# A two-layer RWKV-7 and GLA trunk on eight cores: the four engines' lists of a recurrent step in another order

### What is the reference?

```python
def step(s, inp):
    r_t, w_t, k_t, kk_t, a_t, v_t = inp
    s_kk = jnp.einsum('zbhvk,zbhk->zbhv', s, kk_t)
    s = (s * w_t[..., None, :] - s_kk[..., :, None] * (kk_t * a_t)[..., None, :]
         + v_t[..., :, None] * k_t[..., None, :])
    return s, jnp.einsum('zbhvk,zbhk->zbhv', s, r_t)
```

### Which lines change?

The functions that hold several groups are cut: `pe_level` into `pe_lv` and `pe_lt`, `pe_sck` into itself and `pe_n0`, `pe_so` into itself and `pe_oo`, `dve_cum` into `dve_sig` and `dve_scan`, `dve_b2` into itself and `dve_pr`, `pool_opnd` into `pool_ff`, `pool_ro`, `pool_ko` and `pool_ao`, and inline parts of the steps get functions of their own with the same waits. The four lists of a step are then written in another order: z0 of chunk i + 1 now stands at the end of step i, scores scb are those of chunk i + 3 instead of i + 2, the bonus is that of n in the same step instead of n - 1, and its copy on DVE is too. Where `ro` was the last of POOL's operand products, `ao` now is, and the two waits for the last one follow. Steps begin at -3 instead of -2, and the prologue makes four units instead of five. Buffers, banks, instructions and their operands stay as they are. `dve_scb` waits for `oo` of three chunks before, since it now comes a step earlier.

```diff
...
     def pe_scb(pe, c, g):
         pe.wait_ge('dve', 'bo', c, 4 * (g // 4) + 3)
-        pe.wait_ge('pool', 'ro', c, 4 * (g // 4) + 3)
+        pe.wait_ge('pool', 'ao', c, 4 * (g // 4) + 3)
...
+    def pe_n0(pe, c, g):
         it = IT[g % 2]
...
-    def pe_level(pe, c, g, k):
+    def pe_lv(pe, c, g, k):
...
+        ia = IA[s]
...
+        else:
+            pe.wait_ge('act', 'pp', c, g, k - 1)
+        pk = PP[s][(k - 1) % 2]
+        claim(pe, ia, ('act', 'pp', c, g, k))
+        for u in range(4):
+            for o in range(1 if k == 4 else 2):
...
+    def pe_lt(pe, c, g, k):
+
+        s = g % 2
+        it = IT[s]
         pk = PP[s][(k - 1) % 2]
         pe.wait_ge('act', 'pp', c, g, k - 1)
...
+    def pe_oo(pe, c, i):
...
     def pe_step(pe, c, i):
         a, b, n = i + 1, i + 2, i + LEAD
-        A, B, C, N = a >= 0 and a < 32, b < 32, i >= 0, n < 32
-        pe_z0(pe, c, i) if C else None
-        pe_scb(pe, c, b) if B else None
-        pe_bonus(pe, c, n - 1) if n <= 32 else None
-        pe_level(pe, c, a, 2) if A else None
-        pe_u(pe, c, i) if C else None
-        pe_lora(pe, c, n) if N else None
-        pe_sck(pe, c, b) if B else None
-        pe_level(pe, c, a, 3) if A else None
-        pe_so(pe, c, i) if C else None
-        pe_bkt(pe, c, b) if B else None
-        pe_level(pe, c, a, 4) if A else None
-        pe_level(pe, c, b, 0) if B else None
-        pe_level(pe, c, a, 5) if A else None
-        pe_level(pe, c, b, 1) if B else None
+        pe_bkt(pe, c, b) if ok(b) else None
+        pe_lv(pe, c, a, 2) if ok(a) else None
+        pe_lora(pe, c, n) if ok(n) else None
+        pe_n0(pe, c, b) if ok(b) else None
+        pe_u(pe, c, i) if ok(i) else None
+        pe_lt(pe, c, a, 2) if ok(a) else None
+        pe_sck(pe, c, b) if ok(b) else None
+        pe_lv(pe, c, a, 3) if ok(a) else None
+        pe_lv(pe, c, b, 0) if ok(b) else None
+        pe_lt(pe, c, a, 3) if ok(a) else None
+        pe_so(pe, c, i) if ok(i) else None
+        pe_scb(pe, c, b + 1) if ok(b + 1) else None
+        pe_lt(pe, c, a, 4) if ok(a) else None
+        pe_lv(pe, c, a, 4) if ok(a) else None
+        pe_oo(pe, c, i) if ok(i) else None
+        pe_lv(pe, c, b, 1) if ok(b) else None
+        pe_lt(pe, c, a, 5) if ok(a) else None
+        pe_lt(pe, c, b, 1) if ok(b) else None
+        pe_z0(pe, c, i + 1) if ok(i + 1) else None
+        pe_bonus(pe, c, n) if ok(n) else None
...
-            for n in range(1, LEAD - 2):
+            for n in range(1, LEAD - 3):
                 pe_lora(pe, c, n)
                 pe_bonus(pe, c, n - 1)
-            for i in range(-2, 32):
+            pe_bonus(pe, c, LEAD - 4)
+            for i in range(-3, 32):
                 pe_step(pe, c, i)
...
-            act.wait_ge('pool', 'ro', *prev)
+            act.wait_ge('pool', 'ao', *prev)
...
     def act_step(act, c, i):
         a, b, n = i + 1, i + 2, i + LEAD
-        A, B, C, N = a >= 0 and a < 32, b < 32, i >= 0, n < 32
...
-        act_pp(act, c, a, 2) if A else None
...
-        act_gate(act, c, n) if N else None
-        act_pp(act, c, a, 3) if A else None
-        act_gg(act, c, n) if N else None
...
-        act_pp(act, c, a, 4) if A else None
-        if C and i < 16:
...
-        act_pp(act, c, b, 0) if B else None
-        act_exps(act, c, n) if N else None
-        act_pp(act, c, b, 1) if B else None
+        act_bkt(act, c, b) if ok(b) else None
+        act_pp(act, c, a, 2) if ok(a) else None
+        act_gate(act, c, n) if ok(n) else None
+        act_uu(act, c, i) if ok(i) else None
+        act_pp(act, c, a, 3) if ok(a) else None
+        act_gg(act, c, n) if ok(n) else None
+        act_pp(act, c, b, 0) if ok(b) else None
+        act_pp(act, c, a, 4) if ok(a) else None
+        act_exps(act, c, n) if ok(n) else None
+        act_pp(act, c, b, 1) if ok(b) else None
+        act_z0(act, c, i + 1) if ok(i + 1) else None
+        act_ob(act, c, i) if 0 <= i < 16 else None
...
-    def dve_cum(dve, c, n):
+    def dve_sig(dve, c, n):
         dve.wait_ge('act', 'th', c, n)
         ts1(dve, TH, TH, 1.0, ALU.add).then_inc(*dve.tick('sig', c, n))
+
+    def dve_scan(dve, c, n):
...
+    def dve_pr(dve, c, n):
...
     def dve_step(dve, c, i):
         a, b, n = i + 1, i + 2, i + LEAD
-        A, B, C, N = a >= 0 and a < 32, b < 32, i >= 0, n < 32
...
-        dve_bon(dve, c, n - 1) if n <= 32 else None
-        dve_tk(dve, c, a, 2) if A else None
...
-        dve_tk(dve, c, a, 3) if A else None
-        dve_cum(dve, c, n) if N else None
...
-            dve_sb(dve, c, i + 1) if i < 31 else None
-        dve_tk(dve, c, a, 4) if A else None
-        dve_b1(dve, c, n) if N else None
...
-        dve_b2(dve, c, n) if N else None
-        dve_tk(dve, c, a, 5) if A else None
-        dve_tk(dve, c, b, 1) if B else None
+        dve_n0(dve, c, b) if ok(b) else None
+        dve_tk(dve, c, a, 2) if ok(a) else None
+        dve_sck(dve, c, b) if ok(b) else None
+        dve_sig(dve, c, n) if ok(n) else None
+        dve_tk(dve, c, a, 3) if ok(a) else None
+        dve_scan(dve, c, n) if ok(n) else None
+        dve_dd(dve, c, i) if ok(i) else None
+        dve_tk(dve, c, a, 4) if ok(a) else None
+        dve_sb(dve, c, i + 1) if 0 <= i < 31 else None
+        dve_pr(dve, c, n) if ok(n) else None
+        dve_b1(dve, c, n) if ok(n) else None
+        dve_scb(dve, c, b + 1) if ok(b + 1) else None
+        dve_bon(dve, c, n) if ok(n) else None
+        dve_tk(dve, c, a, 5) if ok(a) else None
+        dve_tk(dve, c, b, 1) if ok(b) else None
+        dve_ob(dve, c, i) if 16 <= i < 32 else None
+        dve_b2(dve, c, n) if ok(n) else None
...
-            for n in range(LEAD - 2):
-                dve_cum(dve, c, n)
+            for n in range(LEAD - 3):
+                dve_sig(dve, c, n)
+                dve_scan(dve, c, n)
                 dve_bon(dve, c, n - 1) if n else None
                 dve_b1(dve, c, n)
                 dve_b2(dve, c, n)
+                dve_pr(dve, c, n)
+            dve_bon(dve, c, LEAD - 4)
             dve_sb(dve, c, 0)
-            for i in range(-2, 32):
+            for i in range(-3, 32):
                 dve_step(dve, c, i)
...
-    def pool_opnd(pool, c, n):
+    def pool_ff(pool, c, n):
...
+    def pool_ro(pool, c, n):
...
+    def pool_ko(pool, c, n):
...
+    def pool_ao(pool, c, n):
...
     def pool_step(pool, c, i):
-        a, b, n = i + 1, i + 2, i + LEAD
-        A, B, C, N = a >= 0 and a < 32, b < 32, i >= 0, n < 32
...
-        pool_km(pool, c, n) if N else None
-        pool_xs(pool, c, i + 1) if C and i < 31 else None
-        pool_out(pool, c, i) if C and i % 4 == 3 else None
-        pool_opnd(pool, c, n) if N else None
+        b, n = i + 2, i + LEAD
+        pool_tk0(pool, c, b) if ok(b) else None
+        pool_km(pool, c, n) if ok(n) else None
+        pool_ff(pool, c, n) if ok(n) else None
+        pool_ro(pool, c, n) if ok(n) else None
+        pool_xs(pool, c, i + 1) if 0 <= i < 31 else None
+        pool_ko(pool, c, n) if ok(n) else None
+        pool_ao(pool, c, n) if ok(n) else None
+        pool_out(pool, c, i) if ok(i) and i % 4 == 3 else None
...
```

More of the change, by code:

```diff
@@ L976, in act_wkv @@
                 act_exps(act, c, n - 1)
[L977 to L978 removed]
+            act_exps(act, c, LEAD - 4)
+            for i in range(-3, 32):
                 act_step(act, c, i)
@@ L1136, in z4, with dve_scb, dve_sck @@
         return ap.rearrange("p (z a) t -> p z a t", z=2)
+    def dve_scb(dve, c, b):
+        dve.wait_ge('pe', 'scb', c, b)
+        if b >= 3:
+            dve.wait_ge('pe', 'oo', c, b - 3)
+        elif c:
+            dve.wait_ge('dve', 'wy', c - 1, 7)
+        tt(dve, z4(SCB[b % 3]), z4(u4(PS[SCX][:], 128)), mkB(), ALU.mult).then_inc(*dve.tick('scb', c, b))
+    def dve_sck(dve, c, b):
+        dve.wait_ge('pe', 'sck', c, b)
+        tt(dve, z4(SCK[b % 3]), z4(u4(PS[SCX][:], 128)), mkB(), ALU.mult).then_inc(*dve.tick('sck', c, b))
@@ new lines, in dve_n0, with dve_dd @@
+    def dve_n0(dve, c, b):
+        dve.wait_ge('pe', 'n0', c, b)
+        tt(dve, z4(N0[b % 2]), z4(u4(PS[IT[b % 2]][:, 0:256], 64)), mkN(), ALU.mult).then_inc(*dve.tick('n0', c, b))
+    def dve_dd(dve, c, i):
+        dve.wait_ge('pe', 'ss', c, i)
+        dve.wait_ge('pool', 'xs', c, i)
+        if i % 4 == 1 and i > 4:
+            dve.wait_ge('pool', 'out', c, i // 4 - 1)
+        elif i == 1 and c:
+            dve.wait_ge('pool', 'out', c - 1, 7)
+        tt(dve, DS[i % 2], XS[i % 2], PS[CH0][:, 0:256], ALU.add).then_inc(*dve.tick('dd', c, i))
@@ L1138, in dve_step, with dve_ob @@
+    def dve_ob(dve, c, i):
+        dve.wait_ge('pe', 'oo', c, i)
+        dve.wait_ge('act', 'ob', c, 31 - i)
+        o = Oa[:, 31 - i:i + 1:2 * i - 31]
+        tt(dve, o, o, PS[CH1][:, 0:256].rearrange("p (k a v) -> p k a v", k=2, a=2), ALU.add).then_inc(*dve.tick('ob', c, i))
     def dve_step(dve, c, i):
         a, b, n = i + 1, i + 2, i + LEAD
[L1140 to L1145 removed]
@@ L1340, in pool_wkv @@
             gsc(3)
```

(9 more changed lines are left out.)

111 lines of the change are left out of this document (43 added, 68 removed).

### Where does the old version spend its time?

How to read it: one execution, slowest core, us unless ns; L and a number is a source line. 1 busy time by engine, 2 the same in 40 slices (tenths; PEclk the granted TensorE clock), 3 DMA queues, 4 the chain that set the end, 5 groups by cost and what they waited for, 6 DMA issues and landing times.

```text
span 2362.5 us, 88013 instructions; the slowest of 8 cores (2354.1 to 2362.5 us)
## 1 busy us (share of the span) xinstructions
PE 1766.0 (75%) x35222; PEld 1182.9 (50%) x35304; DVE 1487.0 (63%) x3023; ACT 1210.9 (51%) x2492; POOL 1028.4 (44%) x1395
## 2 busy tenths in 40 slices
PE   1599999767777857777776777785777759798656
PEld 0244444456665536667445666653666634244332
DVE  1577543377776657777646787665777775465446
ACT  2432210566664446766535776544776623464443
POOL 0433321365663346664336666244666431145320
PEclk9999999877777967777885787796878769898878
DMA  9355436011000002000000100000000063310502
GB/s 262 106 129 134 95 73 158 2 19 19 8 9 12 5 2 33 18 9 9 8 5 16 31 9 8 13 5 2 10 13 9 9 165 114 65 37 27 125 10 89
DMA packets 40834, 110.61 MB, mean 47 GB/s; under 512 B 4304, under 2 KB 10960, under 8 KB 37232
## 3 DMA queue, kind: packets, MB, share of 16 engines
q1 hardware_dynamic: 28288, 73.90, 9.8%
q0 software_dynamic: 12144, 31.07, 8.2%
HBM read 110.85 MB, written 25.17 MB: 58 GB/s over the span
## 4 chain that ended last, share of the span: by engine, by line
PE 54%; issue 13%; DVE 13%; ACT 12%; POOL 4%; DMA 2%; DVEq 0%; ACTq 0%; SPq 0%; POOLq 0%
PE ps L273 54%; ACT E L277 5%; DVE E L287 4%; POOL E L287 3%; DVE E L290 3%; DMA E<-ada 2%; DVE G L287 1%; DVE T L1589 1%; DVE E L284 1%; POOL G L287 1%; POOL T L287 1%; DVE HT L281 1%; ACT E L895 1%; ACT E L906 0%; DVE RSG L1723 0%
## 5 line engine op out<-in xcount | busy, mean ns | idle before, releaser
L273 PE MATMUL ps<-E 64*64 64x64 bf16 (+1 forms) x22592 | 747.1, 218 | 212.2 <-ACT E L277 116.3
L273 PEld LDWEIGHTS ps<-E 64*64 64x64 bf16 x22592 | 655.2, 128 | 301.2 <-issue 293.5
L277 ACT ACTIVATE E<-ps 128x512 bf16<-128x512 f32 (+2 forms) x1088 | 535.3, 520 | 420.1 <-PE ps L273 407.2
L287 POOL TENSOR_TENSOR E<-G,E 128x256 f32<-128x256 bf16 (+2 forms) x276 | 235.1, 852 | 392.0 <-ACT E L895 312.4
L287 DVE TENSOR_TENSOR E<-ps,E 128x256 bf16<-128x256 f32 (+1 forms) x704 | 303.3, 443 | 141.7 <-PE ps L273 131.4
L273 PE MATMUL ps<-G,E 64*64 64x64 bf16 (+1 forms) x3544 | 296.9, 230 | 40.0 <-DVE BON L1105 18.2
L287 DVE TENSOR_TENSOR E<-ps,CB 128x512 bf16<-128x512 f32 (+1 forms) x400 | 228.7, 598 | 113.4 <-PE ps L273 112.8
L273 PE MATMUL ps<-HT,E 128*128 128x512 bf16 x1189 | 269.2, 384 | 32.8 <-ACT E L277 12.5
L273 PEld LDWEIGHTS ps<-G,E 64*64 64x64 bf16 (+1 forms) x3544 | 204.9, 126 | 68.2 <-issue 56.2
L273 PE MATMUL ps<-HT,G 128*128 128x512 bf16 x803 | 202.3, 399 | 10.8 <-ACT E L867 5.1
L273 PEld LDWEIGHTS ps<-HT,E 128*128 128x128 bf16 x1216 | 119.1, 99 | 177.7 <-issue 42.5
(11 more groups left out here) (176 smaller groups left out, 2731.2 us busy)
## 6 DMA issues: line engine op xcount, KB each, us to landing
E<-ada SPq DMA_DIRECT2D x48, 512.0 KB, 5.9
x<-G SPq DMA_DIRECT2D x48, 256.0 KB, 2.1
G<-xT SPq DMA_DIRECT2D x8, 1024.0 KB, 21.7
E<-ewt POOLq DMA_DIRECT2D x32, 256.0 KB, 9.6
G<-ewt POOLq DMA_DIRECT2D x32, 256.0 KB, 4.0
G<-x SPq DMA_DIRECT2D x8, 1024.0 KB, 9.9
E<-ewout POOLq DMA_DIRECT2D x2, 2048.0 KB, 18.1
o_wkv<-E SPq DMA_DIRECT2D x32, 128.0 KB, 1.8
```

Of the source, the lines that this page charges most:

```text
L273: return pe.h.matmul(out, lhsT, rhs, start=start, stop=stop)
L277: return act.h.activation(out=out, in_=in_, func=ACT.Copy)
L287: return e.h.tensor_tensor(out=out, in0=a, in1=b, op=op)
```

### How fast was the old version?

| what | us |
|---|---|
| median of 3 runs | 2370.26 |
| lowest and highest | 2368.85, 2444.13 |
| the profiled execution's own time | 2364.04 |
| its span, slowest core (4) | 2362.5 |
| the spans of all cores | 2354.1 to 2362.5 |
| PE, DVE, ACT, POOL busy in the span | 1766.0, 1487.0, 1210.9, 1028.4 |

### What happened to the run time?

The kernel now needs 5.4% less time.

The changed kernel took 2239.62 us in the profiled execution (span 2238.1); its four runs lie between that and 2317.91, and the kernel before has a median of 2371.06 beside them. The ratio is 0.9457, 95% interval 0.9429 to 0.9484: 5.4% faster, 129 us. The forecast was 2238. In some executions of any kernel here the cores of one die are granted a lower clock and the time is some per cent longer; ratios leave those out, and of experiment 2 that leaves a single run.

A forecast was written before the change was run, and what follows sets the result against it. No engine bounded the 8.49 us step; the order of their lists did. 25 steps at 7.3 us save 29.8, light steps 4.2, prologue costs 1: 33 a pass, 132 in four, giving 2238 us; range 2150 to 2350.

The forecast's parts named there:

- light steps: Last seven steps of a pass, which make no operands: 7.5 us each before, to fall by 0.6, between 0 and 1.5.
- prologues: Start of each pass, four units instead of five and one more step ahead: cost 0 to 2 us, taken as 1.
- part 1: PE's list: other products between a level of one chunk and the next cover ACT's copies; up to 1.34 us a step go.
- part 2: Scores computed a step earlier, lora third and bonus last on PE: DVE's mask wait, 0.87 us a step, falls under 0.4.
- the ring over lora's bank: Round trip pr, bonus, copy, lora: claimed as long as the step before, 5.7 us after, shorter than DVE's list.
- part 3: bo moves to the end of DVE's list: its wait of 0.83 us a step for the second exponential goes.
- The step at full clock: Steps with operands: DVE's list first at 6.45 us, PE's instruction breaks of 0.44 counted in full, 6.9 us.
- rival B: PE bounds all, denser lists meeting more instruction breaks: step 7.9 us, light steps 0.3 less, 2303 us; 20 in 100.
- The clock: Granted clock in the passes kept at mean 0.77: 0.54 of the time at full, the rest in half-clock steps of 7.85 us.
- A: Breaks hide in remaining waits and DVE's list sets the step at 6.5 us: 2137 us; 8 in 100.
- C: Waits only change place among the engines' lists and the step stays near 8.4 us: 2355 us; 10 in 100.
- D: Slower: a ring through PE's last group, the bonus, DVE's copy and tk5, 9.1 us a step: 2441 us; 7 in 100.

The follow-up runs named there:

- experiment 2: Changed kernel with 16 more one-column matmuls a step (32 more instructions with their weight loads): 2307.17 us, a single run without a ratio.
- Experiment 1: Changed kernel with PE's levels in pairs again, the alternation of the chunks' levels taken back: 2332.39 us, ratio 0.9827 to the kernel before.
- Experiment 11: Changed kernel with the scores of chunk b and their mask at the front of PE's and DVE's lists again: 2269.93 us, ratio 0.9561.
- experiment 9: Kernel before with bo moved last in DVE's step and pr ahead of t1b, other engines' lists unchanged: 2345.95 us, ratio 0.9897.
- 10: Changed kernel with bo issued right after t1b on DVE again, no longer last: 2263.78 us, ratio 0.953 to the kernel before.
- Experiments 2 to 6: Besides experiment 2 and experiment 3: changed kernel with 8 one-column matmuls, 0.9584; changed without 16 products of oo, 0.9323; kernel before with 16 one-column matmuls, 1.0062.
- experiment 3: Changed kernel with 16 matmuls a step twice as wide and no more instructions: 2246.71 us, ratio 0.9467 to the kernel before.
- experiment 7: Changed kernel with DVE's copy of the bonus behind tk5 and tk1 instead of ahead: 2241.36 us, ratio 0.944 to the kernel before.

### Why was the prediction right, and where it was not?

The total was right: 2238 for 2240. That it is so near is luck, as its terms missed in both directions. In four passes, 25 steps each were to gain 119 us and gained 98 (0.98 a step); the light steps gained 22 for 17, the prologues 2 where 4 were to be lost, and the stretch behind the last pass 5 where nothing was forecast, with 2 lost elsewhere: 125 for 132. Inside the gain of the 25 steps, two larger errors lie against each other: the step lengths at either clock, and the clock.

**PE's waits for ACT and DVE (part 1): right, and its size too.** Up to 1.34 us a step was to go; about 1.0 went. Experiment 1 puts 1.0 back and loses some 90 us of the 129.

**The scores and the masks (part 2): right in kind.** DVE's wait ahead of the masks fell from 0.87 to 0.03 us a step (under 0.4 was asked for). Experiment 11 prices the scores at 25 us. That the ring over lora's bank was as long as the step before was argued from durations and isn't shown by a run of its own.

**bo last (part 3): the wait goes as said, the credit was too large.** The prediction counted 0.83 us a step for DVE. By itself it is worth 0.19 in the old order (experiment 9) and 17/128 = 0.13 in the new one (10). In the old order 0.57 of the 0.83 went into bo's own longer duration and into waits for PE.

**The step at full clock: the term that failed.** The prediction took DVE's list as the first at full clock, 6.45 us, added breaks of 0.44 and had 6.9. Over all cores, the 397 steps of the changed kernel that lie wholly at full clock have a mean of 7.29 us (7.75 in 171 such steps before). It is PE's list that makes them: in the stretch at clock 0.87 its 5.87 us busy a step, 1.23 of breaks and 0.36 of waits for others add up to 7.46 of 7.58 us, while experiment 2 lengthens the step with DVE's work unchanged. The breaks were taken as they stood, 0.44 a step; they are 1.23. The reading of them was right: PE runs out of instructions when it takes many in a row. What was missing is its consequence. The waits for other engines had hidden most of them, and taking the waits away uncovers them, so the breaks had to be sized for a list without waits. Experiments 2 to 6 show it: in steps at full clock 32 instructions more cost 0.36 us here and 0.04 in the kernel before, and twice as wide products 0.05. This is rival B's mechanism, at a smaller size than B gave it (7.9; measured 7.51).

On this the Trainium skill, Runtime: NRT & Kernel Launch, Instruction fetch mechanics, says that fetching overlaps with execution, so that a block crossing is "mostly hidden". The packets of q8 agree with its 256 instructions a block (42 packets for 10402 matmuls and weight loads). In this kernel the crossings are partly hidden by waits before the change (0.44 us a step seen) and largely not after it (1.23), so here the measurement decides against the quoted words.

**The clock: the term that made up for it.** The forecast kept the stage clocks of before, mean 0.77, and so gave 46% of the time to steps of 7.85 us. Those are too short as well: the 3 steps of the changed kernel wholly at half clock take 8.90 us (9.14 in 19 such steps before). But the granted clock rose. Over all cores and steps it is 0.91, where it was 0.80, which puts 0.83 of the time at full clock: 1/(0.83/7.29 + 0.17/8.90) = 7.5, as measured; with the share that the forecast took, 0.54, it would come to 8.0.

In the other kernels the clock of the steps is 0.79 to 0.84 with the old lists, 0.85 with levels in pairs, 0.88 where PE waits for pr, and 0.90 to 0.92 in most variants of the changed order. So it is higher where PE waits less for others. That is not all of it: with the wide products of experiment 3, where PE waits as in the changed kernel, it is 0.95. That the clock follows from the order is what the runs show; why the chip grants it isn't.

**Light steps and prologue.** 5.5 us a pass for 4.2 forecast. The prologue with its first step became 1.5 us a pass shorter. About 1.0 of that is the first step's own gain, so 0.5 is the prologue's, where a cost of 1 was taken: the sign was wrong, the size small.

**Rivals.** A (DVE's list bounds) falls: DVE has 1 us a step left, and experiment 2 lengthens the step without touching DVE. C falls with the waits, which went and did not change place. D's ring is there, as a wait of 0.33 us a step, and experiment 7 shows it to be worth nothing.

**Open.** The 5 us gained behind the last pass, where no line was changed. How much of the 129 us is the clock's: no run could hold it fixed. An estimate comes from the steps. Their mean fell by 0.95 us, and by 0.47 in those wholly at full clock, so about half is the lists' at an unchanged clock and the rest came with the higher clock.

### What carries over to other kernels?

Where a list of many small matmuls waits in places and also stops for no engine at all, count the stops as a cost that grows when the waits go: divide a stretch without waits by its number of instructions, here 16.5 to 17.1 ns each, and set the product beside each engine's busy time as an estimate. Past that point, more work in fewer instructions is nearly free and more instructions are not. When a chain of short dependent steps alternates between two engines, putting an independent group between each pair was worth more here than moving the single waits of the other engine (90 us against 17 to 25), and an operation belongs after what it reads, however long the ring behind it looks.

### What did the hardware show that was not expected?

One-column products of 64 rows cost as much of the step as full ones. In steps at full clock 16 more of them and their weight loads cost 0.36 us and 16 full ones fewer gain 0.38, while 16 products twice as wide cost 0.05. In a dense run at full clock, two one-column products start every 32 ns, as two full ones do.

Nearly every long stop of PE in the dense list ends a fixed time after an instruction packet: 895 of 906 end 1.15 to 1.65 us after one.

bo, the same instruction on the same operands, lasts 428 ns in the kernel before, 632 there when it is last, 674 in the changed one and 718 there when it is early. Two operations of POOL moved the other way, its 128x4 product from 426 to 299 ns and its product with FT from 846 to 612 over the whole run; others became longer, as the first sum with ID2, from 667 to 708 in the second pass. Which of POOL's operations lies beside bo is likely what differs; no run separated it.

The granted clock rose from 0.83 to 0.845 (by core, over the whole run) to 0.887 to 0.895, though PE's list became denser.
